# Feed-forward as passes over subsets of tiles, in-projection in separate streams, two chains on early cores, scales and a weight block loaded first

## The diff under test

1. The FFN's chunks become a list of steps (FFN, tiles, pass, form of silu). On early cores FFN 2 goes by passes over changing pairs and single tiles. On late cores FFN 2 of tiles 6 and 7 goes as passes 0 to 3 of tile 6 alone, then passes 0 to 3 of tile 7 alone, then the last pass of both.
2. The in-projection of a tile becomes separate side streams: keys, queries, and one for each pooling group, with pools for the shared buffers.
3. Early cores have two chains: the in-projection of all tiles, and the attention, out-projection and cross-attention of all tiles. The second has priority 1.5 on both kinds of core.
4. The norm scales (`SC`) are loaded ahead of x, and the first gate/up block between x of tile 0 and x of tile 1.
5. The chip's memory is laid out anew. After the last in-projection 4 (late) or 2 (early) more gate/up slots and 4 more down slots are used. The final norm is written in place, one tile as soon as its FFN 2 is done.
6. The scheduler's cost model takes 290 KB in place of 230 KB per us for loads.

```diff
-CHUNKS = {
-    False: [("f1a", 0, (0, 1, 2), False), ("f1b", 0, (3, 4), True), ("f2a", 1, (0, 1, 2), True), ("f2b", 1, (3, 4), False)],
-    True: [("f1a", 0, (0, 1, 2), False), ("f1b", 0, (3, 4, 5), False), ("f1c", 0, (6, 7), True), ("f2a", 1, (5,), True), ("f2b", 1, (6, 7), False)],
+ALL = (0, 1, 2, 3, 4)
+STEPS = {
+    False: _steps((0, (0, 1, 2), ALL, False), (0, (3, 4), ALL, True),
+                  (1, (0, 1), ALL, True), (1, (2,), (0, 1), True), (1, (2, 3), (2, 3), True), (1, (3, 4), (0, 1), True),
+                  (1, (4,), (2, 3), True), (1, (2, 3, 4), (4,), True)),
+    True: _steps((0, (0, 1, 2), ALL, False), (0, (3, 4, 5), ALL, False), (0, (6, 7), ALL, True),
+                 (1, (5,), ALL, True), (1, (6,), (0, 1, 2, 3), True), (1, (7,), (0, 1, 2, 3), True), (1, (6, 7), (4,), True)),
...
-            self.dma_free += size / 230e3
+            self.dma_free += size / 290e3
...
-                pick = min(ok, key=lambda c: c[0])[2]
+                pick = min(ok, key=lambda c: c[0] - c[2].prio)[2]
...
+    nx = 4 if late else 2
     WGX = {3: tile(("wgx", 0), AW, 4 * K, BF16)}
+    WGX.update({4 + i: tile(("wgx", i), AW + 4 * K * i, 4 * K, BF16) for i in range(nx)})
+    WD.extend(tile(("wdx", i), AW + nx * 4 * K + 1280 * i, 1280, BF16) for i in range(4))
...
+        for si, (which, tiles, j, viaexp) in enumerate(steps):
+            yield from ffn_step(si, which, tiles, j, viaexp, last, seen)
...
+            t = tiles[i]
+            if (which, t) not in seen:
+                yield from wait_for(("xn", which, t))
+                seen.add((which, t))
...
         yield from norm_g(srcs, sb, 512, C_MIX, D, [UN[:, c, :] for c in range(8)], BUN)
         setf(("mixnorm", t))
-        kvf = feed_of([3, 4, 2])
-        yield from rope_k(kvf)
-        yield from latent(kvf)
+        mix.side(keys(feed_of([3, 4, 2])))
+        if mine:
+            mix.side(queries(feed_of([0, 1])))
+            for g in range(4):
+                mix.side(pool_group(g))
...
+        if t == own[-1]:
+            u_free.extend(range(4, 4 + nx))
+            d_free.extend(range(3, 7))
...
-        yield from wait_for(("ffn", 1, t), *[("xat", u) for u in own])
+        yield from wait_for(("ffn", 1, t))
...
+    dma("sp", SC, dr["smallc"], [], [BSC], "c_sc")
     load_x(0, 4)
+    u_fill()
     load_x(1, 2)
     S.head = {e: len(S.ops[e]) for e in S.ENGS}
-    dma("sp", SC, dr["smallc"], [], [BSC], "c_sc")
...
         mix.side(chain(*[inproj_g(t) for t in range(8)]))
-        mix.side(chain(*[g(t) for t in own for g in (attn_g, wout_g, xattn_g)]))
+        mix.side(chain(*[g(t) for t in own for g in (attn_g, wout_g, xattn_g)]), prio=1.5)
     else:
-        mix.side(chain(*[g(t) for t in own for g in (inproj_g, attn_g, wout_g, xattn_g)]))
+        mix.side(chain(*[inproj_g(t) for t in own]))
+        mix.side(chain(*[g(t) for t in own for g in (attn_g, wout_g, xattn_g)]), prio=1.5)
```

More of the change, by code:

```diff
@@ L28, with _steps @@
 LAST_TILES = (5, 6, 7)
-CHUNKS = {
-    False: [("f1a", 0, (0, 1, 2), False), ("f1b", 0, (3, 4), True), ("f2a", 1, (0, 1, 2), True), ("f2b", 1, (3, 4), False)],
-    True: [("f1a", 0, (0, 1, 2), False), ("f1b", 0, (3, 4, 5), False), ("f1c", 0, (6, 7), True), ("f2a", 1, (5,), True), ("f2b", 1, (6, 7), False)],
+def _steps(*parts):
+    out = []
+    for which, tiles, js, viaexp in parts:
+        out.extend((which, tiles, j, viaexp) for j in js)
+    return out
+ALL = (0, 1, 2, 3, 4)
[5 more added lines that the diff above has]
+                 (1, (5,), ALL, True), (1, (6,), (0, 1, 2, 3), True), (1, (7,), (0, 1, 2, 3), True), (1, (6, 7), (4,), True)),
+}
+XSLOT = {
+    False: [(0, 0, 0), (0, 1, 1), (0, 2, 2), (0, 3, 0), (0, 4, 1), (1, 0, 0), (1, 1, 1), (1, 2, 0), (1, 3, 1), (1, 4, 2)],
+    True: [(0, 0, 0), (0, 1, 1), (0, 2, 2), (0, 3, 0), (0, 4, 1), (0, 5, 2), (0, 6, 0), (0, 7, 1), (1, 5, 0), (1, 6, 1), (1, 7, 0)],
 }
@@ L367, in program @@
         slot_of.update({5: 0, 6: 1, 7: 2})
-    chunks = CHUNKS[late]
+    steps = STEPS[late]
+    xslot = {(w, t): i for w, t, i in XSLOT[late]}
     def reg(off, nbytes, dt=F32):
@@ L442, in program @@
     BH = [[sbuf(("H", s, c), s * 16 * K + c * 2 * K, 2 * K) for c in range(8)] for s in range(5)]
+    WGU = [tile(("wgu", i), take(4 * K), 4 * K, BF16) for i in range(3)]
+    SC, BSC = tile("sc", take(NSC * 4), NSC * 4)
     WQKf, BWQK = tile("wqk", take(2 * K), 2 * K, BF16)
@@ L466, in program @@
     EX = [tile(("ex", i), SGO + i * 2 * K, 2 * K) for i in range(2)]
-    WGU = [tile(("wgu", i), take(4 * K), 4 * K, BF16) for i in range(3)]
     WDO = take(4 * K)
@@ L477, in program @@
     AW = at[0]
-    o_un = take(8 * K)
+    o_un = take(8 * K) if late else None
     o_zp = take(4 * K + 128)
@@ L482, in program @@
     o_ct, o_st = take(2 * K), take(2 * K)
-    o_qnt = take(2 * K)
-    NPT = 6
+    o_qnt = [take(K), take(K)] if late else [ATO + 14 * K, take(K)]
+    NPT = 8
     NR = 5 if late else 3
@@ L503, in program @@
     HN = reg(o_hn, 8 * K, BF16).rearrange("p (c t) -> p c t", c=8)
-    BHN = [sbuf(("hn", c), o_hn + c * K, K) for c in range(8)]
+    BHN = [sbuf(("hn" if late else "un", c), o_hn + c * K, K) for c in range(8)]
     ZP = [tile(("zp", i), o_zp + 2112 * i, 2112) for i in range(2)]
@@ L508, in program @@
     CT, ST = tile("ct", o_ct, 2 * K), tile("st", o_st, 2 * K)
-    QNT = [tile(("qnt", i), o_qnt + i * K, K, BF16) for i in range(2)]
+    QNT = [tile(("qnt", i), o_qnt[i], K, BF16) for i in range(2)]
     RING = [tile(("blk", i), o_ring + 2 * K * i, 2 * K, BF16) for i in range(NR)]
@@ L518, in program @@
     ACC = [tile(("acc", i), o_acc + 2 * K * i, 2 * K) for i in range(2)]
-    RC = [tile(("rc" if late else "acc", i), o_rc + 2 * K * i, 2 * K) for i in range(2)]
+    RC = [tile(("acc", i), o_rc + 2 * K * i, 2 * K) for i in range(2)]
     OL = reg(o_ol, 4 * K, BF16).rearrange("p (h t) -> p h t", h=4)
@@ L576, in program @@
     ring = Pool(S, range(NR))
+    un_pool = Pool(S, [0])
+    hn_pool = Pool(S, [0]) if late else un_pool
+    tmp_pool = Pool(S, [0])
+    zp_pool = Pool(S, range(2))
     cnt = {"sg": 0, "pt": 0, "rc": 0}
@@ L613, in load_x, with norms_g @@
         setf(("x", t))
[L615 to L620, removed]
+    def norms_g():
+        used = {}
+        for which, t, i in XSLOT[late]:
+            if i in used:
+                yield from wait_for(("gu",) + used[i])
+            used[i] = which, t
             yield from wait_for(("xat", t) if which else ("x", t))
@@ L634, in u_fill @@
+    WD.extend(tile(("wdx", i), AW + nx * 4 * K + 1280 * i, 1280, BF16) for i in range(4))
+    LASTP = len(PASSES) - 1
+    for si, (_, _, j, _) in enumerate(steps):
+        u_pend.extend((si, f) for f in range(*PASSES[j]))
+        if j < LASTP:
+            d_pend.extend((si, m) for m in range(8))
     def u_fill():
         while u_free and u_pend:
-            tag, which, f = u_pend.popleft()
+            si, f = u_pend.popleft()
             sl = u_free.pop(0)
             wf, wb = WGU[sl] if sl < 3 else WGX[sl]
-            u_slot[tag, f] = sl, wf.rearrange("p (g c n) -> p g c n", g=2, c=8), wb
@@ L640, in u_fill @@
[L640 to L645, removed]
-            sl = d_free.pop(0)
[L647 to L651, removed]
-        nt = len(tiles)
[L653 to L658, removed]
+            u_slot[si, f] = sl, wf.rearrange("p (g c n) -> p g c n", g=2, c=8), wb
@@ new lines, in u_fill, with d_fill, ffn_g @@
+            dma("pool", wf, dr["wgu"][steps[si][0]][f], [], [wb], ("wgu", sl))
+            setf(("wgu", si, f))
+    def d_fill(cur):
+        while d_free and d_pend and not any(steps[x][2] == LASTP for x in range(cur, d_pend[0][0])):
+            si, m = d_pend.popleft()
+            sl = d_free.pop(0)
+            d_slot[si, m] = sl
+            dma("pool", WD[sl][0], dr["wd"][steps[si][0]][steps[si][2], m], [], [WD[sl][1]], ("wd", sl))
+    def ffn_g():
+        u_free.extend([1, 2, 3])
+        u_fill()
+        last = {}
+        for si, (which, tiles, j, _) in enumerate(steps):
+            for t in tiles:
+                last[which, t] = si
+        seen = set()
+        for si, (which, tiles, j, viaexp) in enumerate(steps):
+            yield from ffn_step(si, which, tiles, j, viaexp, last, seen)
@@ new lines, in ffn_step, with unit @@
+    def ffn_step(si, which, tiles, j, viaexp, last, seen):
+        nt = len(tiles)
+        f0, f1 = PASSES[j]
+        AT = [[tile(("at", nt, f, i), ATO + (f * nt + i) * K, K, BF16) for i in range(nt)] for f in range(f1 - f0)]
+        def unit(f, i):
+            t = tiles[i]
+            if (which, t) not in seen:
+                yield from wait_for(("xn", which, t))
+                seen.add((which, t))
+            xn, bxn = XN[xslot[which, t]], BXN[xslot[which, t]]
+            _, wg, wb = u_slot[si, f]
@@ L692, in release @@
         def release(f):
-            sl = u_slot[tag, f][0]
-            if sl < 3:
+            sl = u_slot[si, f][0]
+            if sl != 3:
```

(85 more changed lines are left out.)

96 lines of the change are left out of this document (38 added, 58 removed).

## What the kernel has to compute

```python
h = x
h = h + 0.5 * swiglu(rmsnorm(h, ffn1_norm), w_gate1, w_up1, w_down1)
z = rmsnorm(h, mix_norm) @ w_in
c_q, c_kv, k_rope, z_pool = split(z, [256, 384, 448])
a = mla_group(c_q, c_kv, k_rope, positions, ...)   # causal latent attention, 4 heads
p = pool_group(z_pool, pool_w, pool_scale)         # means over the last 2, 4, 8, 16 tokens
h = h + concatenate([a, p]) @ w_out
h = h + memory_cross_attention(rmsnorm(h, xattn_norm), rmsnorm(mem, mem_norm), w_mq, w_mkv, w_mo)
h = h + 0.5 * swiglu(rmsnorm(h, ffn2_norm), w_gate2, w_up2, w_down2)
out = rmsnorm(h, final_norm)
```

## Baseline

| what | value |
|---|---|
| time, median of 3 runs | 1958.27 us (1952.08 to 1959.82) |
| the profiled execution's own time, and its span on the slowest core, core 5 | 1959.47 us, 1957.9 us |
| spans of the early cores 0, 2, 4, 6 | 1944.0, 1940.7, 1941.8, 1938.0 us |
| spans of the late cores 1, 3, 5, 7 | 1954.2, 1943.6, 1957.9, 1951.2 us |
| busy on core 5: PE, DVE, ACT | 1832.2 us (94%), 1005.8 us (51%), 727.9 us (37%) |
| chain that ended last, core 5 | PE 83%, DVE 6%, ACT 5%, issue 3%, DMA 3% |
| PE waited on core 5 for DVE line 416, DVE line 406, ACT line 402, the DMA of `wd` | 36.8, 36.3, 24.8, 5.8 us |
| PE busy and granted clock, core 2, 650 to 800 us | 135.59 of 150 us, 0.97 |
| the same, core 2, 800 to 950 us | 112.39 of 150 us, 0.86 |
| the same, core 2, 950 to 1100 us | 131.82 of 150 us, 0.94 |
| the same, core 5, 1900 to 1958 us | 38.52 of 58 us, 0.86 |

### Its profile

One profiled execution on the slowest core, in us unless ns is written; L12 is line 12 of the kernel. 1 busy time (PEld: TensorE's weight loads), 2 busy tenths in 40 slices (PEclk: granted clock), 3 DMA queues, 4 the chain that ended last, 5 costly groups with the idle time before them and its releaser, 6 DMA issues.

```text
span 1957.9 us, 26182 instructions; the slowest of 8 cores (1938.0 to 1957.9 us)
## 1 busy us (share of the span) xinstructions
PE 1832.2 (94%) x8362; PEld 786.7 (40%) x8362; DVE 1005.8 (51%) x1632; ACT 727.9 (37%) x1255; POOL 174.7 (9%) x332
## 2 busy tenths in 40 slices
PE   5899999989999999999999999999998998799996
PEld 1345445433444444444443444333343223244442
DVE  2264552454434244755566575667654883433335
ACT  3222223256320100544465534555543773310114
POOL 0021111100001010000000000001100000011110
PEclk9899999998999999999999999999999998899998
DMA  8177878762543233255422333534465002245442
GB/s 212 33 131 145 158 139 153 120 189 64 117 112 57 47 56 50 43 102 108 87 55 39 61 65 112 119 62 74 75 135 125 11 2 81 75 71 81 77 64 97
DMA packets 94686, 176.40 MB, mean 90 GB/s; under 512 B 25680, under 2 KB 46544, under 8 KB 93392
## 3 DMA queue, kind: packets, MB, share of 16 engines
q0 software_dynamic: 47232, 100.36, 33.4%
q1 hardware_dynamic: 47312, 74.26, 12.1%
HBM read 255.78 MB, written 19.14 MB: 140 GB/s over the span
## 4 chain that ended last, share of the span: by engine, by line
PE 83%; DVE 6%; ACT 5%; issue 3%; DMA 3%; SPq 1%; DVEq 0%; ACTq 0%; POOL 0%; POOLq 0%
PE ps L398 83%; ACT arena L402 4%; DVE arena L416 3%; DVE arena L406 3%; DMA arena<-wd 2%; ACT L402 1%; DMA arena<-smallc 1%; SPq L224 0%; DMA arena<-w_moR 0%; SPq L430 0%; ACTq L208 0%; DVEq L208 0%; DVEq L175 0%; ACT arena L422 0%; POOL arena L430 0%
## 5 line engine op out<-in xcount | busy, mean ns | idle before, releaser
L398 PE MATMUL ps<-arena 128*128 128x512 bf16 (+2 forms) x8362 | 1832.2, 379 | 111.9 <-DVE arena L416 36.8
L398 PEld LDWEIGHTS ps<-arena 128*128 128x128 bf16 (+1 forms) x8362 | 786.7, 98 | 1157.1 <-issue 336.8
L402 ACT ACTIVATE arena<-ps 128x512 bf16<-128x512 f32 (+3 forms) x677 | 377.2, 585 | 888.6 <-PE ps L398 801.9
L406 DVE TENSOR_TENSOR arena<-ps,arena 128x512 bf16<-128x512 f32 (+1 forms) x396 | 273.2, 691 | 660.1 <-PE ps L398 436.5
L416 DVE SCALAR_TENSOR_TENSOR arena<-ps,arena 128x512 f32<-128x512 f32 (+1 forms) x454 | 307.0, 691 | 154.1 <-PE ps L398 142.7
L402 ACT ACTIVATE arena<-arena 128x512 bf16<-128x512 f32 (+2 forms) x417 | 246.9, 626 | 129.3 <-DVE arena L416 54.1
L406 DVE TENSOR_TENSOR arena<-arena 128x512 f32<-128x512 f32 (+8 forms) x456 | 257.3, 619 | 51.1 <-ACT arena L402 42.2
L416 DVE SCALAR_TENSOR_TENSOR arena<-arena 128x512 bf16<-128x512 f32 (+2 forms) x236 | 160.2, 730 | 54.1 <-ACT arena L402 34.7
L430 POOL DMA_DIRECT2D arena<-wgu x110 | 58.3, 530 | 1250.8 <-PE ps L398 1228.1
L430 POOL DMA_DIRECT2D arena<-wd x160 | 85.4, 535 | 445.2 <-PE ps L398 445.2
L422 ACT CAST arena<-ps 128x256 bf16<-128x256 f32 (+1 forms) x94 | 44.4, 478 | 110.3 <-PE ps L398 106.4
(11 more groups left out here) (15 smaller groups left out, 17.4 us busy)
## 6 DMA issues: line engine op xcount, KB each, us to landing
arena<-wgu POOLq DMA_DIRECT2D x110, 512.0 KB, 5.3
arena<-wd POOLq DMA_DIRECT2D x160, 160.0 KB, 3.5
arena<-win_s SPq DMA_DIRECT2D x46, 256.0 KB, 3.1
arena<-x SPq DMA_DIRECT2D x16, 512.0 KB, 6.9
arena<-x SPq DMA_DIRECT2D x8, 1024.0 KB, 11.7
arena<-wo_s SPq DMA_DIRECT2D x24, 256.0 KB, 2.6
arena<-xk_s SPq DMA_DIRECT2D x24, 256.0 KB, 2.6
arena<-vo_s SPq DMA_DIRECT2D x24, 256.0 KB, 2.6
```

What stands on the lines that cost most here:

```text
L398: S.add("pe", lambda e: e.matmul(out, lhsT=lhsT, rhs=rhs, start=start, stop=stop), reads, writes, cost=c)
L402: S.add("act", lambda e: e.activation(out=out, in_=in_, func=func, **kw), reads, writes, cost=0.17 + cols(out) * 0.00085, table=table)
L406: S.add(eng, lambda e: e.tensor_tensor(out=out, in0=in0, in1=in1, op=op), reads, writes, cost=c)
```

## On the chip

New time over old: 0.9897, so faster.

The changed kernel takes 1935.35 us (median of 4 runs, 1933.72 to 1938.41) against 1956.43 us for the kernel before (1952.08 to 1959.82, 4 runs in all). The ratio is 0.9897, with a 95% interval of 0.9875 to 0.992: about 21 us faster.

The account below looks back on a forecast made before the run. The prediction took PE, busy 94% of the span, to bound the kernel, with late cores setting the end. It summed 1958 - 28 - 8 + 5, less about 6, to 1921 us, with 1896 to 1948 us in 8 cases of 10.

Parts of the forecast that it names:

- The largest term: Late cores, 1500 to 1700 us: tile 6's lone passes fill PE's idle and slow-clock stretch, gaining 28 us.
- the hole: At 1500 to 1700 us, 32 us of PE idle plus 10 us of lower clock, while tiles 6 and 7's chunk waits.
- Tile 6 alone fills two thirds of the hole, 28 us.: Late cores, 1500 to 1700 us: tile 6's passes 0 to 3, about 104 us of PE, gain 28 of 42 us.
- its charge for the lone tile: Tile 7 alone on late cores: 5 us charged as a loss, with extra slots fetching ahead.
- 5 us for tile 7 alone, which needs 148 GB/s.: Tile 7 alone: 20 gate/up and 32 down blocks for 104 us of PE need 148 GB/s; 5 us charged.
- The way to slower, loads hardly overlapped.: Lone tiles: 218 us of loads against 104 us of PE; if half the 114 us excess stays, about 1978 us.
- the prediction's slow case: Lone tiles' loads hardly overlap and half the excess of 114 us stays: about 1978 us; chance of slower 0.06.
- 8 us at the start, from loading the norm scales first.: Kernel start: scaling begins at 29.16 us, held by the scales' load; loading them first gives some 8 us.
- now competes with x: Kernel start: the weight block competes with the load of x; no separate size given.
- 6 us in the middle.: Middle of the kernel: better filled waits gain about 6 us.
- Late cores still set the end.: End of the kernel: early cores, already 14 us lower, gain more, so late cores set the time.

Follow-up runs that it names:

- the three kernels with the old code: The kernel before (1956.43 us), the same with tiles 6 and 7 split (1974.81 us), and the same with the final norm early (1946.94, 1947.01 us).
- the five with the changed code: The changed kernel (1935.35 us), and it with the pair back (1938.74, 1939.92), all tile 6 passes first (1927.0), tile 2's x later (1933.41), final norm held (1945.43).
- the eight kernels: The kernel before, the changed kernel, two variants of the former and four of the latter; times from 1927.0 to 1974.81 us.

## Looking back

### Why the prediction was right in size and wrong in its main step

The prediction was 1921 us, 1896 to 1948 us, and faster with a chance of 0.87. The kernel took 1935.35 us against 1956.43 us: right in direction and inside the range, with 21 us gained where 37 us were forecast. The largest term did not bring what it was said to bring, the start went the other way, and the main cause was not in the sum at all. That these misses partly cancel is luck.

Below, "the last quarter" is a late core's time from its load of the last down weights of tile 5's FFN 2, near 1480 us, to its end. It fell from 470.3 to 453.5 us in the mean of the late cores.

**The main cause of the measured gain.** Before, the final norm of tile 5 waited until the cross-attention of all tiles was done, and so became free together with the norm of tile 7, for which the matrix engine was waiting. It went first on the scalar and vector engines. From the last addition of tile 7's cross-attention to the first FFN 2 matmul of the pair it took 16.8 us. The change lets the final norm go as soon as its own tile is done. With this one wait put back into the changed kernel, the time rose from 1935.35 to 1945.43 us, and the last quarter by 11.0 us. With it taken out of the kernel before, and the norm written in place, and nothing else changed, the time was 1947 us against about 1957 us, the last quarter 8.7 us shorter, and the interval of 16.8 us shrank to 5.9 us. The diff shows this line. The prediction named the wait for tile 7 as the cause of the hole and didn't look at what the vector engine did in its last 10 us.

A rule bears on this. The Trainium skill, page "TensorE: Matmul & The Clock Gate", in the passage on queue depths under "Architectural detail: the array is 16× 32×32, not 1× 128×128", says that ACT and DVE are strict first-in, first-out. The trace agrees as far as it goes: DVE did all eight multiplications of the final norm (5.39 us) and only then those that the matrix engine waited for.

**"Tile 6 alone fills two thirds of the hole, 28 us."** The mechanism was right and the net size wrong. The hole filled: on core 7 the matrix engine did 818 matmuls between 1500 and 1700 us in place of 688. With tiles 6 and 7 put back as a pair it did 718, so 100 of the 130 belong to tile 6's lone passes, about 22 us at 0.2165 us each. But the next 200 us then held 911 matmuls in place of 836, and 75 matmuls are about 16 us given back. (The mark near 1480 us comes 8 us earlier with the pair; counted from the mark, the lone passes add 107 matmuls in the first 250 us and take 78 from the next 150, which says the same.) With the pair, the last quarter was only 5.8 us longer. This work had been the dense end of the pair. Moved ahead, it leaves tile 7's cross-attention and norm at 1750 to 1800 us (43.81 us busy of 50, clock 0.90) and then a lone tile. The prediction counted the filled hole as gain and left out what stands open where the filler is taken from. Together with its charge for the lone tile it expected 23 us from the two, and they brought 5.8 us.

One more run shows both a filler that runs out and an end that can be shortened. With tile 6's last pass done before tile 7 too, the last quarter was 6.4 us shorter and the kernel took 1927.0 us. About 3.4 us of this lie ahead, where the matrix engine waited 0.29 us in place of 2.42 us for tile 7's norm. The other 3.0 us lie behind the last down products, where tile 6's final norm no longer comes ahead of tile 7's.

**"5 us for tile 7 alone, which needs 148 GB/s."** The size fits and the reason was wrong. After, the matrix engine was busy 47.33 of 50 us while tile 7 was alone, against about 49 us for the pair: 2 us in 50, so between 4 and 5 us in the 115 us of its four passes, by estimate. The waits there are not for loads. At a DMA share of 0.91 the wait at the end of a group of five blocks was for the chain exp, ln, exp and two multiplications of the last block. With one tile no other tile's work stands between gate/up and down:

```profile
1800.77 1.49 DVE L424 TENSOR_TENSOR arena<-ps,arena 128x512 f32<-128x512 f32 x2 [1.97 <-ACT arena L420]
1802.40 26.06 PE L416 MATMUL ps<-arena 128*128 128x512 bf16 x120 [1.34 <-DVE arena L424]
```

**The way to slower, loads hardly overlapped.** It did not come about here, but without the new slots the waits are there. With tiles 6 and 7 split in the kernel before, with its three gate/up and three down slots rotating, the matrix engine waited 22.4 us for weights at 1790 to 1960 us and the kernel took 1974.81 us. That this is near the 1978 us of the prediction's slow case is chance: that sum held 57 us of waits and all the other gains.

**"8 us at the start, from loading the norm scales first."** An early first scaling is worth that much, but the change didn't get it. In the kernel before, one late core happened to get its scales early: it scaled at 20.57 us where the others did at 28.48 to 29.16 us, and it issued the last down weights of its first FFN chunk at 382.9 us where the others did at 391.5 to 392.8 us. In the changed kernel all late cores scale at 19.8 to 22.3 us, and yet they reach this mark at 394.6 to 399.0 us. The start became 7.4 us longer in the mean, not 8 us shorter. The prediction took the early scaling as a gain of the whole start and charged nothing for the weight block that, in its words, "now competes with x". The second half of x of tile 1 came only at 29 to 30.5 us, where before the scalar engine had squared all of tile 1 by 23 to 25 us. Holding the load of tile 2 back didn't cure it (1933.41 us). By 60 us the matrix engine had done 91 to 94 matmuls, as on the late cores before with late scales, so the gain was gone by then. More is lost later, as at 200 to 250 us, where on core 7 it was busy 47.81 us against 49.52 us. Whether the weight blocks hold x back, and what else lengthens the start, stays open.

**"6 us in the middle."** Right, though the mark near 1480 us doesn't show it, since the longer start hides it. Between the mark of the first chunk and that near 1480 us the late cores took 1091.5 us in the mean before and 1083.3 us after, 8.2 us less. All twelve late cores of the three kernels with the old code lie between 1088.2 and 1094.0 us, and all twenty of the five with the changed code between 1078.6 and 1086.6 us. Which part of the change brings this wasn't tried.

So the late cores' 17.6 us in the mean are 7.4 us lost at the start, 8.2 us gained in the middle and 16.8 us in the last quarter.

**"Late cores still set the end."** Right: the early cores gained about 80 us and ended at 1859 to 1863 us, more than 70 us below the slowest late one. What of the early cores' parts brought this wasn't tried, since it doesn't touch the time.

### What to carry to other kernels

When an engine of the critical path waits for a chain of small operations, read by their outputs which operations run in that chain, and not only on which engine: here 9 to 11 us were work with no hurry that one wait had released at the worst moment. Filler that is moved into a hole must be subtracted where it stood; it is worth only the difference between the two places, and a smaller unit of work leaves its own gaps at every change of phase. A total that hasn't moved can hide a loss and a gain: set a second mark before you call a term unseen. With two kinds of cores, only the gain of the slower kind counts.

### What the runs showed of the hardware

A lone tile's weights, with three slots of each kind, stalled the matrix engine for 22.4 us while the DMA share was only 0.71 and 0.79; with seven slots of each, in the changed kernel, the share reached 0.91 in the same work and the waits for weights were 5.6 us over the whole span. That suggests that the number of blocks in flight bound the time and not the engines' throughput, but the slots were not changed alone.

A small load can wait long behind large ones. The 61 KB of norm scales, issued at 15.83 us and 1.1 us ahead of four weight blocks of 512 KB, were there for a scaling at 20.57 us. Issued at 18.87 us, 3.2 us behind the first of these blocks, they held the scaling until 28.48 us. The order of issue differs from core to core in one kernel, and the late cores of the three kernels with the old code agree with this; no experiment set it. The difference stays: ahead of the mark near 1480 us one and the same kernel differed by up to 12.7 us from core to core (1469.0 to 1481.8 us in the kernel before with the early final norm, where the first mark came at 380.6 and 391.9 us), and behind it by 2.4 us, and by at most 3.8 us in any of the eight kernels. To compare kernels by their traces, differences between marks were much sharper than whole spans.
